# A two-block hybrid layer on one core: VectorE's order behind the norms, the norm sums, the number of early blocks and the place of three small jobs

## The diff under test

- VectorE's order at the start: rows are scaled and split in twos, the low parts of weight blocks 0 and 1 come right behind the first two rows, and the squares of the first norm go to eight buffers of their own and are added up afterwards. All eight rows with the root come before the products of the convolution's first two blocks, with low parts of weights between them.
- ScalarE copies the convolution's first two groups out of PSUM instead of VectorE's multiplication by the root; VectorE applies the root's square to the product of two of them and the root to the third factor.
- The first three norms' sums: VectorE adds the eighth square too, and one product with ones (two for the doubled norm) gives the sum. The fourth norm keeps two. The sum stands after the last block of the first three, or one tile later in a pair of blocks.
- Five value blocks instead of four run on rows without the root.
- The lower bounds are made in the second step of the down product instead of behind the value blocks, and X is scaled for the spill by pairs in four later blocks.
- The spatial bias is added by VectorE, from rows broadcast by the load, instead of by a product with ones.

```diff
...
@@ -195,7 +195,7 @@
 EARLY, MIXED, FFN_ROWS, SECOND_EARLY, SECOND = range(5)
 LATE = 2
-V_EARLY = 4
+V_EARLY = 5
 
 def stream():
...
@@ -315,9 +315,11 @@
         sq = place("sq", [P, 2, T], F32, F + 96 * K)
         sq_b = place("sq_b", [P, 2, T], F32, F + 100 * K)
-        scaled = place("scaled", [P, 2, T], F32, F + 104 * K)
-        rs = place("rs", [P, T], F32, F + 108 * K)
-        sums_b = place("sums_b", [P, T], F32, F + 110 * K)
+        rs = place("rs", [P, T], F32, F + 104 * K + 128)
+        sums_b = place("sums_b", [P, T], F32, F + 106 * K + 128)
+        scaled = place("scaled", [P, 2, T], F32, F + 108 * K + 128)
+        rs_square = place("rs_square", [P, T], F32, F + 113 * K)
+        sq_first = place("sq_first", [P, KT, T], F32, F)
         rs_b = place("rs_b", [P, T], F32, tok_at)
         n_tmp = place("n_tmp", [P, T], F32, tok_at)
...
@@ -517,19 +519,21 @@
                                             stop=stop and k == KT - 1 and j == 2)
                         if k == KT - 1:
                             ins.then_inc(block_done, 1)
-                    if between and k == KT // 2:
+                    if between and k == KT // 2 + 1:
                         between()
-            def stat(summed, squared, both=False):
-
-                for part, (total, last) in enumerate(((sums, sq), (sums_b, sq_b))[:2 if both else 1]):
-                    if part == 0:
-                        pe.wait_ge(n_sum, summed)
-                    pe.matmul(side[part][:], ones, total[:], start=True, stop=False)
-                for part, (total, last) in enumerate(((sums, sq), (sums_b, sq_b))[:2 if both else 1]):
-                    if part == 0:
-                        pe.wait_ge(n_sq, squared)
-                    pe.matmul(side[part][:], ones, last[:, (KT - 1) % 2], start=False, stop=True).then_inc(n_stat, 1)
+            def stat(n, both=False):
+
+                pe.wait_ge(n_sum, KT * (n + 1))
+                for part, total in enumerate((sums, sums_b)[:2 if both else 1]):
+                    pe.matmul(side[part][:], ones, total[:], start=True, stop=True).then_inc(n_stat, 1)
+
+            def last_stat():
+
+                for count, s, total in ((3 * KT + KT - 1, n_sum, sums[:]), (4 * KT, n_sq, sq[:, (KT - 1) % 2])):
+                    pe.wait_ge(s, count)
+                    ins = pe.matmul(side[0][:], ones, total, start=s is n_sum, stop=s is n_sq)
+                ins.then_inc(n_stat, 1)
             def turn(use, src, chunks):
...
@@ -544,14 +548,11 @@
                 pe.matmul(side[2][:], ones, src, start=True, stop=True).then_inc(t_done, 1)
             U = (u_high, u_low)
-            def first_norm():
-                pe.wait_ge(s_cst, 16)
-                stat(KT - 1, KT)
-
             EARLY_ROWS = (early_high, early_low)
             pair_blocks(("conv_c", 0), ("conv_v", 0), EARLY_ROWS, s_split, KT * EARLY)
-            first_norm()
             wblock(("conv_b", 0), EARLY_ROWS)
+            pe.wait_ge(s_cst, 16)
+            stat(0)
             for j in range(1, KT):
                 for name in ("conv_c", "conv_v", "conv_b"):
                     wblock((name, j), EARLY_ROWS if j < LATE else U,
...
@@ -660,7 +661,7 @@
             for j in range(KT):
                 wblock(("o", j), (m_high, m_low), ready=None if j else (m_split, 0))
-            pair_blocks(("up1", 0), ("up3", 0), U, s_split, KT * FFN_ROWS, between=lambda: stat(2 * (KT - 1), 2 * KT))
+            pair_blocks(("up1", 0), ("up3", 0), U, s_split, KT * FFN_ROWS, between=lambda: stat(1))
             for j in range(1, FT):
                 wblock(("up1", j), U)
                 wblock(("up3", j), U)
...
@@ -711,10 +712,8 @@
                 pe.wait_ge(t_free, TURN[("mix", j)] + 1)
                 wait_for(pe, f4_free, FOURTH[("mix", j)])
-                pe.matmul(side[4][:].rearrange("p (c t) -> p c t", c=NCH), ones,
-                          bs_row[:, j:j + 1].to_broadcast([P, NCH, P]), start=True, stop=False)
                 for n in range(NCH):
-                    ins = pe.matmul(side[4][:, n * P:(n + 1) * P], vt[:, n], ws_t[:, j], start=False, stop=n == NCH - 1)
+                    ins = pe.matmul(side[4][:, n * P:(n + 1) * P], vt[:, n], ws_t[:, j], start=True, stop=True)
                 ins.then_inc(f4_done, 1)
             def output(h):
...
@@ -786,7 +785,7 @@
                 wblock(("pa", j), (ya_high, ya_low), ready=None if j else (ya_split, 0))
             for j in range(KT):
                 wblock(("out", j), U, ready=None if j else (n_split, 0))
-            stat(4 * (KT - 1), 4 * KT)
+            last_stat()
         def lbcol(k, d, h):
             return lbc[:, k, d * KT + h:d * KT + h + 1]
...
@@ -824,38 +823,51 @@
             def square(n, j, x, second=None):
-                if n:
-                    act.wait_ge(x_added, (n - 1) * KT + j + 1)
+                act.wait_ge(x_added, (n - 1) * KT + j + 1)
                 if j > 1:
-                    act.wait_ge(n_sum, n * (KT - 1) + j - 1)
+                    act.wait_ge(n_sum, n * KT + j - 1)
                 ins = act.activation(sq[:, j % 2], x, ACT.Square)
                 if second is not None:
                     ins = act.activation(sq_b[:, j % 2], x, ACT.Square, scale=second)
                 ins.then_inc(n_sq, 1)
             act.preload_act_table_set(LOG_SET)
-            for k in range(KT):
+            def first_square(k):
+                act.activation(sq_first[:, k], X[:, k], ACT.Square).then_inc(n_sq, 1)
+
+            for k in range(2):
                 cast(EARLY, k, early_high)
-                square(0, k, X[:, k])
-                if k < 2:
-                    high(k)
+            for k in range(2):
+                high(k)
+            for k in range(2, KT):
+                cast(EARLY, k, early_high)
+                first_square(k - 2)
+            for k in range(KT - 2, KT):
+                first_square(k)
             high(2)
+            evac(("conv_c", 0), stage[:, 0, 0])
+            high(3)
+            evac(("conv_v", 0), stage[:, 0, 1])
+            high(4)
             act.wait_ge(s_init, 1)
             power(rs, side[0][:], 1, 1.0 / D, eps[:, 0:1])
             for k in range(2):
                 cast(MIXED, k, u_high)
-            at = 2
-            for j in range(KT):
+            evac(("conv_b", 0), stage[:, 0, 2])
+            high(5)
+            for k in range(2, 5):
+                cast(MIXED, k, u_high)
+            evac(("conv_c", 1), stage[:, 1, 0])
+            high(6)
+            for k in range(5, KT):
+                cast(MIXED, k, u_high)
+            evac(("conv_v", 1), stage[:, 1, 1])
+            high(7)
+            evac(("conv_b", 1), stage[:, 1, 2])
+            for j in range(LATE, KT):
                 for c, name in enumerate(("conv_c", "conv_v", "conv_b")):
-                    if (name, j) != ("conv_c", 0):
-                        ahead((name, j))
-                    if j < LATE:
-                        if name != "conv_c":
-                            for k in range(at, min(at + 2, KT)):
-                                cast(MIXED, k, u_high)
-                            at += 2
-                        continue
-                    wait_for(act, a_used, j - 1)
+                    ahead((name, j))
+                    act.wait_ge(a_used, j - 1)
                     evac((name, j), stage[:, j % 2, c])
             ahead(("dt", 0))
...
@@ -1021,12 +1033,22 @@
                 ahead(("up3", j))
                 act.wait_ge(f_conv, j + 1)
                 act.activation(h1_conv[:], h1_conv[:], ACT.Silu).then_inc(f_silu, 1)
+            def bounds():
+
+                act.wait_ge(lb_v, 1)
+                act.activation(lbc[:, 1], lbc[:, 1], ACT.Exp).then_inc(lb_a, 1)
+                act.wait_ge(lb_v, 2)
+                act.activation(lbc[:, 1], lbc[:, 1], ACT.Ln).then_inc(lb_a, 1)
+                act.activation(lbc[:, 2], lbc[:, 2], ACT.Ln).then_inc(lb_a, 1)
+
             for j in range(KT):
                 for part in range(3):
                     ahead(("down", j, part))
                 if j == 0:
                     act.preload_act_table_set(LOG_SET)
                 else:
+                    if j == 2:
+                        bounds()
                     cast(SECOND_EARLY, j - 1, u_high)
                     square(2, j - 1, X[:, j - 1], pcol("final_norm_w", j - 1))
             cast(SECOND_EARLY, KT - 1, u_high)
...
@@ -1047,12 +1069,7 @@
             for k in range(4, KT):
                 cast(SECOND, k, n_high_rows)
             ahead(("v", 3))
-
-            act.wait_ge(lb_v, 1)
-            act.activation(lbc[:, 1], lbc[:, 1], ACT.Exp).then_inc(lb_a, 1)
-            act.wait_ge(lb_v, 2)
-            act.activation(lbc[:, 1], lbc[:, 1], ACT.Ln).then_inc(lb_a, 1)
-            act.activation(lbc[:, 2], lbc[:, 2], ACT.Ln).then_inc(lb_a, 1)
+            ahead(("v", 4))
 
             def gate_abs(h):
...
@@ -1347,22 +1364,26 @@
```

(126 more changed lines are left out.)

## The program it belongs to

```python
def rmsnorm(x, w, eps):
    return x * rsqrt(mean(x * x, -1) + eps) * w

# first block
u = rmsnorm(x, norm_mix_w, 1e-5)
b_a, c_a, v_a, ... = split(u @ w_in)
y_a = (b_a * causal_conv3(c_a * v_a, conv_a_w)) @ w_a_out
y_s = gated_group_rmsnorm(ssd_scan(...), z, ssd_norm_w) @ w_s_out
h = x + (sigmoid(gate_a) * y_a + sigmoid(gate_s) * y_s) @ w_o
v = rmsnorm(h, norm_ffn_w, 1e-5)
h1, h3 = split(v @ w_up)
h = h + (silu(causal_conv3(h1) + b) * h3) @ w_down
x = rmsnorm(h, final_norm_w, 1e-5)

# second block
h = rmsnorm(x, norm_w_2, 1e-6)
q, f_fwd, f_bwd, i, g_a, u, v, g_b, m_a, m_b = split(h @ w_in_2)
lb = cumsum(softmax(lower_bounds_2, 0), 0) - softmax(lower_bounds_2, 0)[0]
y_a = hgrn2(q, f_fwd, f_bwd, i, g_a, lb, gnorm_w_2)
mixed = einsum("gts,bnsgc->bntgc", w_s_2, layernorm(gelu(v))) + b_s_2.T[None, None, :, :, None]
y_b = gelu(u) * mixed * silu(g_b)
x = x + (sigmoid(m_a) * (y_a @ w_proj_a_2) + sigmoid(m_b) * (y_b @ w_proj_b_2)) @ w_out_2
out = rmsnorm(x, final_norm_w_2, 1e-6)
```

## Baseline

| | |
|---|---|
| median of 3 runs | 1807.75 us (1806.46 to 1808.27) |
| profiled execution: own time, span | 1806.58 us, 1804.7 us |
| busy TensorE, VectorE, ScalarE | 1770.3 us (98%), 1150.4 us (64%), 855.7 us (47%) |
| TensorE busy in 0 to 62 us | 44.95 us, granted clock 0.97 |
| TensorE busy in 40 to 50 us | 7.16 us, granted clock 0.83 |
| TensorE busy in 62 to 1080 us | all the time |
| TensorE busy in 1080 to 1180 us | 93.65 us, granted clock 0.97 |
| TensorE busy in 1180 to 1804.7 us | 613.65 of 624.7 us |

### Its profile

The page is one execution under the profiler, slowest core; times in us unless marked ns, Lnnn a source line. Parts: engine busy times, 40 slices in busy tenths (PEclk is TensorE's granted clock), DMA queues, the critical chain, the costliest instruction groups (busy, mean ns, idle before and its releaser), DMA issues.

```text
span 1804.7 us, 21278 instructions
## 1 busy us (share of the span) xinstructions
PE 1770.3 (98%) x8334; PEld 1450.5 (80%) x8334; DVE 1150.4 (64%) x1687; ACT 855.7 (47%) x1184; POOL 27.0 (1%) x51
## 2 busy tenths in 40 slices
PE   6999999999999999999999999899999999999997
PEld 4888888878777888888888887788888888888886
DVE  6744246777785645676775445667668767768564
ACT  4323234766768413322222333576576567565422
POOL 0000000000000000000000000000000000000000
PEclk9999999999999999999999999999999999999999
DMA  4333222333322222222322332622222222222322
GB/s 151 115 101 118 94 94 89 104 94 100 100 94 88 84 103 95 94 94 94 100 99 94 105 106 102 224 83 82 72 81 71 70 71 75 77 82 71 128 94 82
DMA packets 48420, 174.71 MB, mean 97 GB/s; under 512 B 5552, under 2 KB 5680, under 8 KB 47680
## 3 DMA queue, kind: packets, MB, share of 16 engines
q1 hardware_dynamic: 43712, 155.45, 25.6%
q0 software_dynamic: 4608, 17.89, 3.3%
HBM read 164.87 MB, written 4.26 MB: 94 GB/s over the span
## 4 chain that ended last, share of the span: by engine, by line
PE 96%; DVE 2%; ACT 1%; issue 0%; DMA 0%; SPq 0%; DVEq 0%; ACTq 0%
PE bank L498 82%; PE bank L693 3%; PE bank L516 2%; PE bank L623 2%; PE bank L625 1%; PE bank L538 1%; PE bank L585 1%; PE bank L702 1%; DVE w_low L1300 0%; DVE scaled L1341 0%; ACT w_high L804 0%; PE bank L740 0%; PE bank L729 0%; PE bank L717 0%; PE bank L714 0%; PE bank L606 0%
## 5 line engine op out<-in xcount | busy, mean ns | idle before, releaser
L498 PE MATMUL bank<-u_high,w_high 128*128 128x512 f32 x1560 | 618.9, 397 | 0.0
L498 PE MATMUL bank<-u_low,w_high 128*128 128x512 f32 x1560 | 607.9, 390 | 0.0
L498 PE MATMUL bank<-u_high,w_low 128*128 128x512 f32 x1560 | 607.9, 390 | 0.0
L804 ACT ACTIVATE w_high<-raw 128x1024 fp32r<-128x1024 f32 x285 | 300.6, 1055 | 539.9 <-PE bank L498 536.8
L1300 DVE TENSOR_TENSOR w_low<-raw,w_high 128x1024 fp32r<-128x1024 f32 x285 | 348.4, 1223 | 299.9 <-ACT w_high L804 294.5
L498 PEld LDWEIGHTS bank<-u_high,w_low 128*128 128x128 f32 x1560 | 292.9, 188 | 62.2
L498 PEld LDWEIGHTS bank<-u_high,w_high 128*128 128x128 f32 x1560 | 293.1, 188 | 61.3 <-issue 3.4
L498 PEld LDWEIGHTS bank<-u_low,w_high 128*128 128x128 f32 x1560 | 293.3, 188 | 58.5 <-issue 1.0
L1110 ACT ACTIVATE XL<-XL 128x512 f32<-128x512 f32 x56 | 35.3, 630 | 75.3 <-DVE XL L1749 46.8
L1379 DVE TENSOR_TENSOR h_raw<-bank,rs 128x512 f32<-128x512 f32 x44 | 30.4, 691 | 62.6 <-PE bank L498 55.3
L498 PE MATMUL bank<-f_high,w_low 128*128 128x512 f32 x176 | 69.5, 395 | 0.0
(11 more groups left out here) (337 smaller groups left out, 2545.9 us busy)
## 6 DMA issues: line engine op xcount, KB each, us to landing
raw<-stream SPq DMA_DIRECT2D x285, 512.0 KB, 3.3
rows<-running POOLq DMA_DIRECT2D x32, 256.0 KB, 4.0
X<-x_t SPq DMA_DIRECT2D x4, 512.0 KB, 7.5
u_high<-n_high_rows POOLq DMA_DIRECT2D x2, 1024.0 KB, 7.9
u_low<-n_low_rows POOLq DMA_DIRECT2D x2, 1024.0 KB, 11.2
residual<-X POOLq DMA_DIRECT2D x4, 512.0 KB, 11.6
X<-residual POOLq DMA_DIRECT2D x4, 512.0 KB, 5.6
out_t<-X SPq DMA_DIRECT2D x8, 256.0 KB, 2.0
```

The costliest lines, as they stand in the source:

```text
L498: ins = pe.matmul(acc[:], w[:, k], x[:, at + k], start=start and k == first and j == 0, stop=stop and k == KT - 1 and j == 2)
L804: act.activation(w_high[:, n % HI_RING], raw[:, n % RAW_RING], ACT.Copy).then_inc(hi_done, 1)
```

## A guess before measuring

The prediction took TensorE, busy for 98% of the span, to set the time. Its terms, 6.9 (bias) + 0.9 (second norm) + 4 (start) + 6 (values), made about 18 us, so 1790 us, range 1783 to 1797.

## Timing with the edit

Change in run time: -0.49%.

The changed kernel takes 1798.75 us (median of 5 runs, 1797.91 to 1799.19). The ratio to the kernel before is 0.9951 with a 95% interval of 0.9936 to 0.9965, so it is faster by about half a per cent, 9.0 us, where 18 us had been forecast. The profiled execution took 1799.16 us, and its span is 1797.4 us.

A forecast was written before the change was run, and what follows sets the result against it.

The forecast's parts named there:

- The step that failed: Value blocks: the 5.0 us wait for w_low vanishes, as scaling X and the bounds leave that place.
- The bias on VectorE: Spatial bias: eight two-pass products of 0.86 us leave TensorE, 6.9 us gained; VectorE's extra addition hides in idle time.
- The second norm's sum in one product: Second norm: it loses one sum product on TensorE, 0.9 us gained.
- The start and the convolution: First norm's region: TensorE starts near 10.7 instead of 13.31; about 4 us kept after new waits, saved product included.
- Three new waits: Convolution: work on conv blocks 0 and 1 precedes later low parts; waits of 1 to 2 us, together 4.5.
- The value blocks: Value blocks: 6 us from the ended 5.0 us wait, regained clock and two products fewer, despite a 1.9 us wait.
- The way to a slower kernel: New conv-region waits last three times as long, and VectorE's additions and scalings stall weight splits: 22 us lost, 1812 us.

## Looking back

### Why the kernel gained half of what was forecast

The gain came from products taken off TensorE (6.4 us by the bias alone), an earlier start and the end of a 5.0 us wait, and 8.8 us of it were lost again. The main cause of that loss: the lower bounds were moved into the down product in VectorE's second step and ScalarE's third. VectorE waited 14.2 us for ScalarE's exponential, ScalarE stood behind three weight copies that each needed a finished block of TensorE, and TensorE ran out of the low parts of weights that VectorE makes. It idled 6.7 us and ran the next block at a granted clock of 0.72; in all 8.8 us were lost there. With ScalarE's part one step earlier and nothing else changed, the kernel took 1789.7 us instead of 1798.75, VectorE's wait was 0.3 us, and TensorE's clock in that stretch 1.00. With the move alone made on the kernel before, the time rose from 1807.37 to 1812.35 us.

Below, the lead is how much earlier TensorE begins the same weight block in the profile of the changed kernel than in that of the kernel before.

- **The step that failed.** The forecast of 18 us (1790) let a 5.0 us wait behind the first value blocks vanish because the bounds and the scaling of X left that place. It priced what their leaving gives and put their cost in the down product, where they arrived, at nothing: no term of the sum names it. That place cost 8.8 us. TensorE had no wait there before, and the small operations' busy time did fit; a wait between two engines at different steps of their loops did not.
- **The bias on VectorE, 6.9 us forecast.** Right: with the product put back the changed kernel took 1805.14 us, 6.4 us more, and the lead grew by 6.9 us from the second f block (1185.27 against 1185.29) to the end of the last weight product (1785.40 against 1792.36). Eight products of 0.86 us stood on an engine without slack, and eight additions of 0.69 us moved to one with slack.
- **The second norm's sum in one product, 0.9 us forecast.** Right by the traces: the lead grew by 0.87 us between the first up1 block (726.74 against 729.67) and the second (738.57 against 742.37), and the norm's sum stands between the two.
- **The start and the convolution, 4 us forecast.** Nearly right: 3.6 us are kept at the third conv_b block (63.03 against 66.62 us). TensorE starts at 11.08 instead of 13.31 us (10.7 forecast), but at the first conv_b block only 1.1 us of that are left (24.78 against 25.84): twelve of its first products start 0.43 us apart and not 0.23, against six before. Three new waits of 4.5 us together were forecast; the trace has two, shown here from 0 to 80 us of the kernel after:

```profile
PE bank L518 <- DVE w_low L1317: 11.1, 1, 11.1
PE bank L500 <- DVE w_low L1317: 3.4, 2, 1.8
```

- **The value blocks, 6 us forecast.** The lead grew by 6.3 us from the fourth row block of down to the first f block (from 4.99 us behind to 1.31 us ahead), and 1.3 us of that were lost again up to the second f block, so 5.0 us stayed. The 5.0 us wait went, as forecast, and in its place stands a new wait of 2.4 us for the low part of the sixth value block (1.9 forecast). With four value blocks on rows without the root instead of five the changed kernel took 1796.78 us against 1798.75, so the fifth bought nothing that can be measured. The clock ran low again behind the 2.4 us wait, which the forecast had taken as regained; window of the kernel after:

```profile
1132.00:1139.00 7.00, 7.00 (x26) 5.50 (x25) 6.23 (x11) 4.06 (x7) 0.65 (x2) 0.76 1.07 419
```

- **The way to a slower kernel** that was named, stalls of the low parts by added work on VectorE, came true on a small scale only: at the second f block TensorE waits 1.1 us for a low part where it did not wait before, and this took the 1.3 us named above. VectorE's last two moved scalings of X take 1.41 us from 1157.98, and the work behind them starts at 1159.31, as late as before (1159.30), so that the low part comes no earlier although TensorE does. That the scalings are the cause is argued from this; no run tests it. The large stall came in the down product, from a wait and not from work.

Of the terms, 6.9 + 0.9 + 2.9 (what of the start is left at the first up1 block) + 5.0 less 8.8 make 6.9 us, against 7.3 us between the two profiled spans (1804.7 and 1797.4); the rest lies behind the last weight product. The medians differ by 9.0 us, as single executions scatter by about 1 to 2 us.

### What to carry to other kernels

Work that passes between two engines and back is best placed at the same point of both engines' orders. Small operations put on an idle engine are priced by where the engine they wait for stands in its own order, and that order is checked for waits on the engine the move was to spare. Follow each wait of the moved code until it ends in work already done; here it ended in a block that TensorE had yet to finish.

### What was not expected of the hardware

The same 2.4 us wait of TensorE, behind the same blocks, cost clock in one trace and none in two others: the 7 us that follow it had a granted clock of 0.76 in the changed kernel (1132 to 1139 us), of 1.00 in the one with ScalarE's bounds a step earlier (1123 to 1130 us) and of 1.00 in the one with the bias by a product again (1133 to 1140 us), and the sixth value block took 7.22, 5.65 and 5.66 us. So 1.6 us of a single trace can come from the clock alone. The low clock is a mixture in time of TensorE's two levels, 1.2 and 2.4 GHz: between 1132.55 and 1135.93 us the block's products start about 0.43 us apart, before and behind that 0.23.

The Trainium skill, "TensorE: Matmul & The Clock Gate", section "What's actually happening", says that the half rate is the default and that activity releases it; the traces agree, by a granted clock of 0.72 behind the 6.7 us wait and of 1.00 in the same place where that wait is gone. The same section calls the number of slow products at a kernel's start run-variable; the traces agree: in the changed kernel and in the one with four early value blocks TensorE starts at 11.08 and 11.09 us, and the first products that start more slowly are twelve in one and eight in the other.
